# Four layer norms of a transformer stack: statistics kept per token, spread over the features by TensorE, with one projection panel inside each norm

## What was changed

The weight stream now has the first projection panel of `ple_w_proj` ahead of the up projection and the second where both stood. Each norm therefore has one projection panel (`filled_norm`). The sums are taken per token: 128 x 128 blocks of the data are the stationary operand against two columns of ones (`tokens`), which gives four pairs of columns; VectorE and ScalarE form mean, variance, root and reciprocal on 128 x 8 numbers. Matmuls of a broadcast column against the identity (`along_tokens`) spread the mean and the reciprocal over features, between tiles of the projection panel. Scaled chunks go to four PSUM banks as a ring; ScalarE writes `bh` and `x` from it; `bl` of even chunks is made by VectorE, of odd chunks by GpSimd. After the second norm two gate panels now run side by side as well. The split of `p` moves from the last down projection to the panels before the first norm, and a square root on one column comes ahead of the statistics.

```diff
+        by_tok = sb("by_tok", [P, 64])
+        tok_part, tok_sums = by_tok[:, 0:16], by_tok[:, 16:32]
+        tok_mean, tok_square = by_tok[:, 16:24], by_tok[:, 24:32]
+        tok_var, tok_sd, tok_inv = by_tok[:, 32:40], by_tok[:, 40:48], by_tok[:, 48:56]
...
-            def stream_norm(square, bcol, ple_layer=None):
-
-                if ple_layer is not None:
-                    split(Idx(0, w.p + 3))
+            def stream_norm(square, bcol, q):
+
+                split(Idx(0, w.p + 3))
                 square(NC - 1)
-                act.wait_ge(ln_mu, w.ln + 1)
-                nc.scalar.activation(sd, psum[:, 2, :], ACT.Square).then_inc(ln_dsq, 1)
+                nc.scalar.activation(by_tok[:, 56:57], eps[:, 0:1], ACT.Sqrt)
                 act.wait_ge(ln_var, w.ln + 1)
-                nc.scalar.activation(sd, s1, ACT.Sqrt, bias=eps[:, 0:1]).then_inc(sd_ready, 1)
+                nc.scalar.activation(tok_sd, tok_var, ACT.Sqrt, bias=eps[:, 0:1]).then_inc(sd_ready, 1)
+
+                def ring(c):
+                    return psum[:, 4 + c % 4, :]
+
+                def high(c):
+                    act.wait_ge(t_ready, NC * w.norm + c + 1)
+                    ins = nc.scalar.activation(bh[0][:, c, :], ring(c), ACT.Identity, bias=pcol(*bcol(c)))
+                    if c % 2 == 0:
+                        ins.then_inc(ln_hi, 1)
+
+                def whole(c):
+                    if c % 2 == 0:
+                        act.wait_ge(ln_low_even, NC // 2 * w.ln + c // 2 + 1)
+                    nc.scalar.activation(x[:, c, :], ring(c), ACT.Identity, bias=pcol(*bcol(c))).then_inc(nhi_ready, 1)
+                projected(q, 0)
+                high(0)
+                projected(q, 1)
+                high(1)
+                whole(1)
+                projected(q, 2)
+                projected(q, 3)
+                whole(0)
+                for c in range(2, NC, 2):
+                    high(c)
+                    high(c + 1)
+                    whole(c + 1)
+                    whole(c)
                 w.ln += 1
                 w.norm += 1
-                if ple_layer is not None:
-                    for i in range(4):
-                        projected(0, i)
-                for c in range(NC):
-                    act.wait_ge(t_ready, NC * (w.norm - 1) + c + 1)
-                    nc.scalar.activation(bh[0][:, c, :], x[:, c, :], ACT.Identity, bias=pcol(*bcol(c)))
-                    nc.scalar.activation(x[:, c, :], x[:, c, :], ACT.Identity, bias=pcol(*bcol(c))).then_inc(nhi_ready, 1)
-                    if ple_layer is not None and c < 4:
-                        projected(1, c)
-                if ple_layer is not None:
-                    split(Idx(0, w.p + 4))
-                    w.mid += 6
-                    w.p += 2
-                    w.g += 8
+                w.mid += 3
+                w.p += 1
+                w.g += 4
...
-            def norm_streamed(gcol):
-
-                m0 = NC * w.ln
+            def norm_streamed(gcol, bcol):
+
+                m0, n0 = NC * w.ln, NC * w.norm
 
                 def less_mean(c):
                     nc.vector.tensor_tensor(x[:, c, :], x[:, c, :], psum[:, 2, :], ALU.subtract).then_inc(ln_sub, 1)
-                dve.wait_ge(ln_dsq, w.ln + 1)
-                dve.wait_ge(ln_ss, w.ln + 1)
-                nc.vector.tensor_tensor(s1, psum[:, 3, :], sd, ALU.subtract).then_inc(ln_var, 1)
+
+                def scaled_x(c):
+                    if c >= 4:
+                        dve.wait_ge(nhi_ready, n0 + (c - 4 if c % 2 else c - 2))
+                    dve.wait_ge(ln_sub, m0 + c + 1)
+                    nc.vector.scalar_tensor_tensor(psum[:, 4 + c % 4, :], x[:, c, :], pcol(*gcol(c)), psum[:, 3, :],
+                                                   ALU.mult, ALU.mult).then_inc(t_ready, 1)
+
+                def low(c):
+                    dve.wait_ge(ln_hi, NC // 2 * w.ln + c // 2 + 1)
+                    nc.vector.scalar_tensor_tensor(bl[0][:, c, :], psum[:, 4 + c % 4, :], pcol(*bcol(c)),
+                                                   bh[0][:, c, :].bitcast(F32), ALU.add, ALU.subtract).then_inc(ln_low_even, 1)
+                dve.wait_ge(ln_early, w.ln + 1)
+                link(nc.vector.tensor_copy(tok_part, psum[:, 3, 0:16]))
+                dve.wait_ge(ln_late, w.ln + 1)
+                nc.vector.tensor_tensor(tok_sums, psum[:, 6, 0:16], tok_part, ALU.add).then_inc(ln_mean, 1)
+                dve.wait_ge(ln_mean, w.ln + 1)
+                link(nc.vector.scalar_tensor_tensor(tok_var, tok_mean, -1.0, tok_mean, ALU.mult, ALU.mult))
+                nc.vector.tensor_tensor(tok_var, tok_var, tok_square, ALU.add).then_inc(ln_var, 1)
+                dve.wait_ge(sd_ready, w.ln + 1)
+                nc.vector.reciprocal(tok_inv, tok_sd).then_inc(ln_inv, 1)
+                dve.wait_ge(ln_mean_spread, w.ln + 1)
                 less_mean(0)
                 less_mean(1)
-                dve.wait_ge(sd_ready, w.ln + 1)
-                link(nc.vector.reciprocal(rs, sd))
-                for c in range(NC):
-                    dve.wait_ge(ln_sub, m0 + c + 1)
-                    nc.vector.scalar_tensor_tensor(x[:, c, :], x[:, c, :], pcol(*gcol(c)), rs,
-                                                   ALU.mult, ALU.mult).then_inc(t_ready, 1)
+                dve.wait_ge(ln_inv_spread, w.ln + 1)
+                for c in range(0, NC, 2):
+                    scaled_x(c)
+                    scaled_x(c + 1)
                     if c + 2 < NC:
                         less_mean(c + 2)
+                    low(c)
+                    if c + 3 < NC:
+                        less_mean(c + 3)
                 w.norm += 1
                 w.ln += 1
-                w.op += NC
+                w.op += NC // 2
+                w.p += 1
+                w.g += 4
...
-            residual_streamed(ALPHA)
+            residual_streamed(ALPHA, lambda: ple_low(0))
...
-            def norm(bo, src=x):
-
-                for c in range(NC):
-                    pool.wait_ge(nhi_ready, NC * w.norm + c + 1)
-                    nc.gpsimd.tensor_tensor(bl[bo][:, c, :], src[:, c, :], bh[bo][:, c, :].bitcast(F32),
+            def norm_odd():
+
+                for i in range(NC // 2):
+                    c = 2 * i + 1
+                    pool.wait_ge(nhi_ready, NC * w.norm + 2 * i + 1)
+                    nc.gpsimd.tensor_tensor(bl[0][:, c, :], x[:, c, :], bh[0][:, c, :].bitcast(F32),
                                             ALU.subtract).then_inc(opnd_pool, 1)
                 w.norm += 1
-                w.op += NC
+                w.op += NC // 2
...
+            def even_and_odd(op):
+
+                def ready(k):
+                    if k % 2:
+                        pe.wait_ge(opnd_pool, op + k // 2 + 1)
+                    else:
+                        pe.wait_ge(ln_low_even, NC // 2 * (w.ln - 1) + k // 2 + 1)
+                return ready
+
             def arriving(bo, ready, sums=lambda: None):
 
 
-                for j in range(2):
-                    pe.wait_ge(lo_ready, w.p + j + 1)
-                    bank_wait((w.g + j) % 2, Idx(0, w.g + j))
                 for k in range(NC):
                     if k == 3:
                         sums()
-                    pe.wait_ge(ready[0], ready[1] + k + 1)
+                    ready(k)
                     c = slice(k * P, k * P + P)
                     for j in range(2):
                         s, b = (w.p + j) % SLOTS, (w.g + j) % 2
+                        if k == 0:
+                            pe.wait_ge(lo_ready, w.p + j + 1)
+                            bank_wait(b, Idx(0, w.g + j))
                         last = three(psum[:, b, :], wh[:, s, c], wl[:, s, c], bh[bo][:, k, :], bl[bo][:, k, :],
                                      k == 0, k == NC - 1)
                         if k == NC - 1:
...
-                total(2, s1, True, False)
+                tokens(3, 0, s1)
                 pe.wait_ge(ln_sq_used, (NC - 1) * (w.ln + 1))
-                total(3, s1c, True, False)
+                tokens(3, 8, s1c).then_inc(ln_early, 1)
                 pe.wait_ge(ln_d, NC * (w.ln + 1))
-                total(2, x[:, NC - 1, :], False, True).then_inc(ln_mu, 1)
+                tokens(6, 0, x[:, NC - 1, :])
                 pe.wait_ge(ln_sq, NC * (w.ln + 1))
-                total(3, sq[:, (NC - 1) % 2, :], False, True).then_inc(ln_ss, 1)
+                tokens(6, 8, sq[:, (NC - 1) % 2, :]).then_inc(ln_late, 1)
                 w.ln += 1
+
+            def tokens(b, at_, rows):
+
+                for tb in range(NB):
+                    out = psum[:, b, at_ + 2 * tb:at_ + 2 * tb + 2]
+                    last = nc.tensor.matmul(out, rows[:, tb * P:tb * P + P], ones[:, 0:2], start=True, stop=True, skip_group_check=True)
+                return last
+
+            def along_tokens(b, factors):
+
+                for tb in range(NB):
```

(115 more changed lines are left out.)

## The program it belongs to

```python
def _layer_norm(x, g, b):
    xf = x.astype(jnp.float32)
    mu = jnp.mean(xf, -1, keepdims=True)
    var = jnp.mean(jnp.square(xf - mu), -1, keepdims=True)
    y = (xf - mu) * lax.rsqrt(var + NORM_EPS)
    return (y * g.astype(jnp.float32) + b.astype(jnp.float32)).astype(x.dtype)

for i in range(DEPTH):                       # DEPTH = 2
    m = mixer_i(x)
    x = _layer_norm(DN_ALPHA * x + m, ln1_g[i], ln1_b[i])
    x = _layer_norm(DN_ALPHA * x + _sq_relu_mlp(x, w_up[i], w_down[i]), ln2_g[i], ln2_b[i])
    gate = jax.nn.sigmoid(x @ ple_w_gate[i] + ple_b_gate[i])
    x = x + gate * (p[i] @ ple_w_proj[i])
```

## The kernel as it stood

| what | value |
|---|---|
| median of 3 runs | 2626.5 us (2622.18 to 2627.39) |
| the profiled execution | 2628.38 us, span 2626.5 us |
| granted TensorE clock, mean over the span | 0.987 |
| PE busy | 2529.6 us (96%) |
| DVE busy | 1319.1 us (50%) |
| ACT busy | 919.7 us (35%) |
| POOL busy | 1161.7 us (44%) |
| chain that ended last | PE 88%, DVE 6%, ACT 3%, issue 1%, POOL 1% |

### One profiled run, no edit

One profiled execution on the slowest core, in us unless ns is written; L12 is line 12 of the kernel. 1 busy time (PEld: TensorE's weight loads), 2 busy tenths in 40 slices (PEclk: granted clock), 3 DMA queues, 4 the chain that ended last, 5 costly groups with the idle time before them and its releaser, 6 DMA issues.

```text
span 2626.5 us, 47068 instructions
## 1 busy us (share of the span) xinstructions
PE 2529.6 (96%) x18452; PEld 2067.2 (79%) x18452; DVE 1319.1 (50%) x1976; ACT 919.7 (35%) x1471; POOL 1161.7 (44%) x688
## 2 busy tenths in 40 slices
PE   8888899999999998999999999999999999999997
PEld 6666688887786876888877888888888878788886
DVE  3655873354504158633456755556658883321113
ACT  4333422222634234222235433333345553332221
POOL 4433544444544445444445322323347754444442
PEclk9999999999999999999999999999999999999999
DMA  6210233323220212323322111111113323232331
GB/s 175 83 41 25 80 96 96 96 96 96 80 96 25 81 33 88 96 96 96 97 88 86 50 43 35 36 49 40 37 50 98 96 80 104 88 99 93 96 97 55
DMA packets 57721, 203.19 MB, mean 77 GB/s; under 512 B 6449, under 2 KB 9177, under 8 KB 57561
## 3 DMA queue, kind: packets, MB, share of 16 engines
q1 hardware_dynamic: 54288, 196.37, 23.4%
q10 hardware_dynamic: 2920, 3.44, 0.7%
q0 software_dynamic: 352, 1.05, 0.1%
HBM read 197.17 MB, written 3.67 MB: 76 GB/s over the span
## 4 chain that ended last, share of the span: by engine, by line
PE 88%; DVE 6%; ACT 3%; issue 1%; POOL 1%; DMA 0%; SPq 0%; DVEq 0%; ACTq 0%; POOLq 0%
PE banks L1908 24%; PE banks L1910 24%; PE banks L1909 24%; PE banks L2350 9%; ACT sb_pa L621 1%; PE banks L2400 1%; PE banks L2118 1%; POOL sb_pa L1795 1%; DVE sb_x L1130 1%; PE banks L2101 1%; PE banks L2041 1%; PE banks L2080 1%; PE banks L2260 1%; PE banks L2251 1%; DVE sb_w L1127 1%
## 5 line engine op out<-in xcount | busy, mean ns | idle before, releaser
L1769 POOL TENSOR_TENSOR sb_wl<-sb_raw,sb_wh 128x1024 fp32r<-128x1024 f32 (+1 forms) x366 | 884.2, 2419 | 1051.9 <-ACT sb_wh L464 1051.4
L1908 PE MATMUL banks<-sb_bh,sb_wh 128*128 128x512 f32 x2656 | 1055.3, 397 | 46.3 <-POOL sb_bl L1781 23.9
L1909 PE MATMUL banks<-sb_bl,sb_wh 128*128 128x512 f32 x2656 | 1042.8, 393 | 0.0
L1910 PE MATMUL banks<-sb_bh,sb_wl 128*128 128x512 f32 x2656 | 1042.8, 393 | 0.0
L1908 PEld LDWEIGHTS banks<-sb_bh,sb_wh 128*128 128x128 f32 x2656 | 502.7, 189 | 172.2 <-issue 47.6
L1910 PEld LDWEIGHTS banks<-sb_bh,sb_wl 128*128 128x128 f32 x2656 | 502.4, 189 | 109.4
L1909 PEld LDWEIGHTS banks<-sb_bl,sb_wh 128*128 128x128 f32 x2656 | 503.1, 189 | 107.0 <-issue 2.2
L464 ACT CAST sb_wh<-sb_raw 128x1024 fp32r<-128x1024 f32 (+1 forms) x366 | 376.5, 1031 | 484.9 <-PE banks L1910 481.8
L2350 PEld LDWEIGHTS banks<-sb_m 64*64 64x64 f32 x5632 | 195.9, 134 | 16.7 <-issue 8.0
L1050 DVE SCALAR_TENSOR_TENSOR sb_x<-sb_x,banks 128x512 f32 x72 | 49.5, 688 | 315.0 <-PE banks L1910 315.0
L2350 PE MATMUL banks<-sb_m 64*64 64x64 f32 (+1 forms) x5632 | 206.8, 229 | 0.6 <-DVE sb_m L1604 0.2
(11 more groups left out here) (343 smaller groups left out, 2640.1 us busy)
## 6 DMA issues: line engine op xcount, KB each, us to landing
sb_raw<-w SPq DMA_DIRECT2D x366, 512.0 KB, 3.5
sb_x<-xT SPq DMA_DIRECT2D x4, 512.0 KB, 7.0
out<-sb_x SPq DMA_DIRECT2D x4, 512.0 KB, 2.6
bias_rows<-sb_brow ACTq DMA_DIRECT2D x1, 1536.0 KB
sb_pj<-pT POOLq DMA_DIRECT2D x2, 512.0 KB, 4.0
sb_t<-bias_rows ACTq DMA_DIRECT2D x1, 512.0 KB, 3.7
sb_sq<-bias_rows ACTq DMA_DIRECT2D x1, 512.0 KB, 4.7
sb_wm<-wm ACTq DMA_DIRECT2D x1, 288.0 KB, 2.9
```

The source lines that it names most:

```text
L1769: nc.gpsimd.tensor_tensor(wl[:, s, 0:cols], raw[:, s, 0:cols], wh[:, s, 0:cols].bitcast(F32), ALU.subtract).then_inc(lo_ready, 1)
L1908: nc.tensor.matmul(out, hi_a, hi_b, start=first, stop=False)
L1909: nc.tensor.matmul(out, hi_a, lo_b, start=False, stop=False)
L1910: return nc.tensor.matmul(out, lo_a, hi_b, start=False, stop=last)
```

## On the chip

The edit hardly moved the run time (-0.39%).

| kernel | median | runs | ratio to the kernel before |
|---|---|---|---|
| before | 2626.09 us | 20 | |
| changed | 2615.97 us (2611.27 to 2621.64) | 20 | 0.9961, 95% interval 0.9955 to 0.9968 |

The change makes the kernel 10.1 us faster. The profiled execution has a span of 2614.5 us (before 2626.5) at a mean granted clock of 0.989.

What follows compares the result with a forecast made beforehand. The prediction took TensorE, busy 96% of the span, as the bound: 29 us lost at norms, less 18 still lost, plus 2, less 4, gives about 9 to 10 us gained: 2617 us, 8 in 10 between 2607 and 2625.

Steps and rivals of the forecast that it cites:

- 18 after: In the changed kernel, each norm was still to lose about 4.5 us of TensorE time, 18 us in all.
- Loss before: In the kernel before, TensorE's idle and slowed time at the norms was put at 14.6 us per layer, 29 us.
- Idle covered: At each first norm, 24 moved projection matmuls (5.4 us) were to cover TensorE's 8.9 us idle after the last sum.
- The clock stays up: At first norms, moved projection was to keep full clock, where half clock for some 5 us had cost about 2.6 us.
- Sooner sums: At each norm, the last short sums were to finish about 0.5 us sooner, 2 us gained in all.
- VectorE's chain limits: At each norm, VectorE makes a chunk each 1.8 us, TensorE wants one each 1.4; first pair 7 us after last sum.
- Late drains: After each second norm, both full banks were to wait for ScalarE's split and table loads, 4 us lost together.

## Afterwards

### Why the prediction was right, and where its steps failed

**What gave the 10.1 us.** Five kernels can be put in a row in which each adds one part to the one ahead. A norm stage is the time from the last residual to the third panel behind the norm; small edits means the moved split of `p` and the later wait for the second panel and bank.

| kernel | median | ratio to the kernel before, 95% interval | four norm stages |
|---|---|---|---|
| before | 2626 us | | 128.5 us |
| and the small edits | 2622.2 | 0.9987 (0.9978 to 0.9996) | 128.3 |
| and one projection panel in each norm, old norm | 2622.1 | 0.9990 (0.9981 to 0.9999) | 128.3 |
| and two gate panels side by side | 2616.0 | 0.9962 (0.9948 to 0.9975) | 121.2 |
| and the new norm: the change | 2616.0 | 0.9961 (0.9955 to 0.9968) | 120.3 |

The main cause is the second gate panel beside the first, with one projection panel moved out of the way: 6.0 us. A gate panel taken alone used 0.68 us of each chunk, and the chunks came 1.69 us apart, so TensorE waited for chunk after chunk at a second norm; a pair has 1.4 us of work for each. The small edits gave about 4 us outside the norms. Moving 24 projection matmuls (5.4 us of work) into the 8.9 us of idle of each first norm gave nothing by itself, as the time came back as waits at the second norm. Statistics per token, spreads, PSUM ring and shared low parts added nothing on top that can be measured, though they save 5.0 us in the norm stages where the projection and gate panels are left as they were (2618.9 us, small edits included).

**A rival that was not run.** No run has the gate pair with both projection panels left at the second norm. An estimate from the trace before: there TensorE comes to the chunks at 668.66 us, 48 matmuls without a wait take 10.9 us, and the last low part is ready at 677.87, so the pair would end near 679.6, 22.3 us after the last sum. With the panel moved and the old norm it ended 22.3 us after the last sum too. By this estimate the gate pair alone gives what the pair and the moved panel give together, as long as the old norm stays. With the new norm the moved panel may count: with both projection panels at the second norm the first chunk was taken 14.5 us after the last sum, so a pair would end after about 25.4 us there, and in the changed kernel it ends after 21.1. That the moved panel is needed is therefore not shown.

**The time was right, partly by luck.** The forecast was 2617 us with 9 to 10 us gained; 2616.0 us were measured. Its sum was 29 us of loss before, less 18 after, plus 2 for sooner sums, less 4 for late bank drains. Counted from the last sum to the end of the second panel behind it, less 0.227 us for each matmul, the kernel before lost 33.8 us and not 29, and the changed one 20.4 and not 18. The sooner sums gave nothing and the drains cost 5. So the norms gave 8.2 us in the traces where 9 were forecast, and the gain outside them, which the sum left out, made up for it.

**Loss before: too small at the second norms.** It was read from the 3.1 us of 20 in which TensorE shows no busy record. A record is longer than the distance between two matmuls, so it covers part of a wait behind it: 48 gate matmuls worth 10.9 us took 15.7, a loss of 4.8 us. That is the loss that the gate pair removes, while the forecast named the covered idle of the first norm as the gain.

**Idle covered: right, but it is not what paid.** Projection does stand where TensorE was idle for 8.90 us. The forecast of 21 us from the last sum to the end of two panels was met at three norms (21.1 us; 22.4 at the fourth), by two misses that cancel: the first chunk was taken after 8.9 us and not 7, and the rest took 12.2 us and not 14.

**The clock stays up: wrong.** The panel was to keep the clock at full speed. In all four norms of the changed kernel the clock falls to half during the short sums or just behind them, with no idle time: 0.59 granted from 289 to 293 us. Lost clock in the four norms (the time at half clock, times one half) is 10.2 us after the change as before it; the first norms went from 10.2 to 3.4, and the second ones, which had none before, to 6.8 (1.7 of it behind the wait for a bank). Before the change a part of it fell on idle time and cost nothing; afterwards TensorE was at work in all of it. With wide sums and no spreads the clock is 1.00 in that stretch. At three of the four norms it fell before the first spread ran, so the spreads are not needed for it. The Trainium skill says in "TensorE: Matmul & The Clock Gate", section "Part 1: The HAM clock gate", that the clock is set by how busy the array was recently; the trace agrees, if busy is not read off the busy records, which show TensorE at 100% here.

**Sooner sums: wrong.** The last short sums were to end 0.5 us sooner than the wide ones, 2 us in all. From the last residual to the end of the last sum it is 2.0 us in both kernels, and 2.35 at the changed kernel's fourth norm, at half clock. The term was worth nothing.

**VectorE's chain limits: mis-sized.** The 4.5 us lost per norm were put down to spreads (2.2 us) and to chunks each 1.8 us. The first pair was expected 7 us after the last sum, and the first low part was in fact ready after 7.6, but TensorE came to it only after 8.9, held by its own projection, spreads and half clock. From then on 48 matmuls worth 10.9 us took 12.2, so waits for chunks cost 1.3 us. TensorE's own row of work, not VectorE, sets the first 9 us. That fits with how little the new norm adds: with both projection panels left at the second norm its first chunk in the first layer is taken 8.8 us after the last residual and not 10.9, and the kernel takes 2618.9 us; with a panel in between, chunks that are ready sooner find TensorE busy, and the first is taken after 10.9 us again.

**Late drains: right in kind, a little larger.** 4 us were forecast for both second norms. Behind two side-by-side gate panels the last matmul of the third panel starts 9.6 us after the last one of the pair in the first layer and 6.4 in the second, where 5.4 are work: 4.1 and 0.9 us, 5 together. The first is a wait of 2.21 us for the bank, behind two table loads of 1.28 us, and half clock after it. The Trainium skill gives 1283 ns for a switch between table sets in "ScalarE activation tables: per-element evaluation and per-set limits", section "What a function is on this engine"; the trace agrees with 1.28 us.

**Not seen at all.** The prediction, and the description ahead of it, took the third block as untouched. But the side-by-side helper also serves that block, and the diff changes the order of its waits. With the small edits alone TensorE's wait at a pair of panels there is 1.20 us and not 1.98. In the changed kernel it is 2.04 us, so this wait is no part of its gain. What its trace shows instead is less lost clock behind the fourth norm, 1.7 us and not 8.5, where 6.3 us were gained. Why the clock stays up there is not shown. The prediction also left out that filling a norm's idle and shortening it draw on the same time: in the norm stages the moved panel with the gate pair saves 7.3 us, the new norm without them 5.0, all of it together 8.2.

**What stays open.** Whether the gate pair needs the moved panel. The price of the statistics per token alone: the run that put only them back (2618.8 us) brought a wait of 3.55 us of its own, for a copy queued behind a chunk. The order of the waits was not separated by a run from the moved split. And the profiled run of the change lost 3.7 us in the second layer's attention, with 5.1 us of lost clock there that neither trace of the kernel before has. Of the five other edited kernels one lost 3.6 us there, two lost 1.0 to 1.1 us and two nothing, so it goes with the clock; whether the change or chance brings it is not known.

### What to carry to other kernels

Work that fills an engine's idle must be followed to where it was taken from: moved alone it was worth nothing (2622.1 us against 2622.2), because the panel that stayed behind then waited for its chunks instead. The time came off only when a second panel used the same chunks (2616.0 us). So at a stage that is held by arriving data, first ask what other work can use each piece as it comes. Before a latency chain is shortened behind such filling, ask whether the waiting engine would be free when the result comes; two cures for one idle stretch don't add. When a shared helper is edited, its other callers belong in the sum.

### What the runs showed of the hardware that was not expected

- The granted clock fell to half in the stretch of short sums (128x2) and spreads (128x128) in all eight norms of the two kernels that have them, at five of them before the first spread ran, and in the changed kernel with TensorE's records at 100% busy. In the three kernels with wide sums and projection behind them it was 1.00 in the same place (288 to 293 us). In the norms of the kernels with wide sums it fell, if at all, only in or behind an idle wait, of 3.1 us or more at the chunks or copies and of about 2 us at a full bank.
- A short fp32 sum costs TensorE as much as a wide matmul of a split panel: four of 2 columns took 0.90 us, 0.23 us each, and the panels' matmuls of 512 columns start 0.23 us apart.
- Two traces of the same kernel agree to 0.1 us at each norm, but two stretches at half clock ahead of the first norm, 1.7 us lost in each, are in one and not in the other.
